# Delta rule: values copied by VectorE in the first slot, small levels in 64x64 blocks from the second slot on

**Profile.** How to read it: one execution, slowest core, us unless ns; L and a number is a source line. 1 busy time by engine, 2 the same in 40 slices (tenths; PEclk the granted TensorE clock), 3 DMA queues, 4 the chain that set the end, 5 groups by cost and what they waited for, 6 DMA issues and landing times. The chain is left out here.

```text
span 2667.8 us, 40911 instructions
## 1 busy us (share of the span) xinstructions
PE 2508.5 (94%) x16808; PEld 1266.1 (47%) x16808; DVE 919.3 (34%) x2052; ACT 662.5 (25%) x1377; POOL 248.7 (9%) x241
## 2 busy tenths in 40 slices
PE   7999899899999999999999989998998999999997
PEld 3554686433433334445544444443357654434443
DVE  2657354412211121567553100013526572210004
ACT  4423884410110011333211111112334221111111
POOL 0100364200000000000100000001004110000001
PEclk9999899999999999999999999999998999999999
DMA  8315304899999983101489999996005159999997
GB/s 319 122 41 187 117 11 153 363 386 429 427 430 430 429 332 139 32 0 64 197 342 399 428 428 428 428 423 239 24 1 199 50 225 387 428 427 429 427 429 288
DMA packets 118013, 736.40 MB, mean 276 GB/s; under 512 B 29127, under 2 KB 32483, under 8 KB 78288
## 3 DMA queue, kind: packets, MB, share of 16 engines
q1 hardware_dynamic: 106656, 703.78, 64.6%
q0 software_dynamic: 7488, 29.10, 2.7%
q10 hardware_dynamic: 3696, 1.06, 0.2%
HBM read 708.11 MB, written 32.55 MB: 278 GB/s over the span
## 5 line engine op out<-in xcount | busy, mean ns | idle before, releaser
L2695 PE MATMUL bank<-ring,expert_in 128*64 128x512 f32 (+1 forms) x1840 | 445.3, 613 | 36.4 <-DMA ring<-in_moe_w_up_dram 17.3
L2695 PEld LDWEIGHTS bank<-ring,expert_in 128*64 128x64 f32 (+1 forms) x1840 | 140.3, 132 | 266.9 <-issue 266.7
L2713 PE MATMUL bank<-ring,hidden_T 128*64 128x512 f32 (+1 forms) x896 | 228.5, 597 | 4.7 <-ACT hidden_T L2571 2.7
L2422 DVE TENSOR_TENSOR hidden<-silu_gate,bank 128x512 f32<-128x512 f32 x32 | 33.8, 1056 | 550.9 <-PE bank L2695 450.8
L1989 PE MATMUL bank<-ring,expert_in 128*64 128x512 f32 x768 | 169.8, 598 | 4.8 <-DMA ring<-in_w_gate_dram 4.8
L2666 PE MATMUL bank<-onehot,x_part 128*128 128x128 bf16 x2880 | 170.5, 219 | 0.0
L2666 PEld LDWEIGHTS bank<-onehot,x_part 128*128 128x128 bf16 x2880 | 163.4, 98 | 1.9 <-issue 1.6
L2695 PE MATMUL bank<-home,expert_in 128*64 128x512 f32 (+1 forms) x320 | 114.1, 599 | 13.0 <-DMA ring<-in_moe_w_up_dram 11.2
L2713 PEld LDWEIGHTS bank<-ring,hidden_T 128*64 128x64 f32 (+1 forms) x896 | 67.6, 129 | 105.5 <-issue 99.8
L686 PE MATMUL bank<-home,ring 128*128 128x512 f32 (+1 forms) x320 | 111.7, 508 | 1.8 <-PEq L216 1.8
L3750 PE MATMUL bank<-x_cols,ring 128*128 128x512 f32 x256 | 111.5, 593 | 1.3 <-PEq L216 1.3
(11 more groups left out here) (720 smaller groups left out, 3951.7 us busy)
## 6 DMA issues: line engine op xcount, KB each, us to landing
ring<-in_moe_w_gate_dram SPq DMA_DIRECT2D x48, 2048.0 KB, 24.4
ring<-in_moe_w_down_dram SPq DMA_DIRECT2D x44, 2048.0 KB, 27.9
ring<-in_moe_w_up_dram SPq DMA_DIRECT2D x42, 2048.0 KB, 27.4
ring<-in_w_gate_dram SPq DMA_DIRECT2D x24, 2048.0 KB, 23.0
ring<-in_w_up_dram SPq DMA_DIRECT2D x24, 2048.0 KB, 20.9
ring<-in_w_down_dram SPq DMA_DIRECT2D x24, 2048.0 KB, 26.4
ring<-in_w_mod_dram SPq DMA_DIRECT2D x12, 2048.0 KB, 10.8
home<-in_moe_w_gate_dram SPq DMA_DIRECT2D x8, 2048.0 KB, 18.3
```

Of the source, the lines that this page charges most:

```text
L2695: mm = pe.matmul(B[2 + 2 * part][rows, :], xe[:, c, rows], ws[e](c), start=(c == 0), stop=(c == NC - 1))
L2713: mm = pe.matmul(B[6 + b][rows, :], hT[:, c, rows], ws[e](c)[:, b * COLS:(b + 1) * COLS], start=(c == 0), stop=(c == NF - 1))
```

**Starting point.**

| | before |
|---|---|
| time, median of 3 runs (lowest to highest) | 2669.92 us (2668.04 to 2674.45) |
| profiled execution: time, span | 2669.59 us, 2667.8 us |
| busy: PE, DVE, ACT, POOL | 2508.5, 919.3, 662.5, 248.7 us |
| delta-rule stage in the trace | about 270.9 to 438.5 us of the span |
| mean granted TensorE clock | 0.978 |

**Computes.**

```
A   = beta * (K K^T) * exp(-|g_i - g_j|), strictly triangular     128 x 128
U   = (I + A)^-1
v'  = U (beta * V - beta * exp(g) * K S)
out = (Q * exp(g)) S + (Q K^T * exp(-|g_i - g_j|), triangular) v'
S   = exp(g_last) * S + (K * exp(g_last - g))^T v'
```

**Patch.** In the first slot the turned values are copied by VectorE and the turned keys by ScalarE: of 12 copies each engine has six, with a semaphore for each. From the second slot on ScalarE cuts two 64x64 diagonal blocks instead of four 32x32 ones. GpSimd multiplies them with masks 64 wide that are loaded at the start, in two operations (the first level's, then levels 1 to 4). TensorE makes the first product of levels 1 to 4 with two 64x64 blocks per head instead of four 32x32 ones. VectorE adds the two halves of the first level's matrix before it subtracts. The masked matrices of levels 1 to 4 lie in other memory, and the load of z starts in the fifth slot instead of the first.

```diff
--- before.py
+++ after.py
@@ -1035,8 +1035,17 @@
                 out.append(a.rearrange("p (a b c) -> p a b c", a=shape[0], b=shape[1]) if len(shape) == 3 else a.rearrange("p (a b) -> p a b", a=shape[0]))
             return out
 
-        masks = [small_masks[:, d, :, :] for d in range(2)]
-        ALs, ACs = two_small(LS, HEADS, SM), two_small(HEADS, SM)
+        masks = two_small(LS, 1, 2 * SM)
+        firsts, ACs = two_small(HEADS, 2 * SM), two_small(HEADS, 2 * SM)
+
+        def later_levels(s, d):
+            if s <= NTC:
+                a = oacc[:, 2 * d:2 * d + 2, :]
+            elif s < LAST:
+                a = (kT, vT)[d][:, 0:NTC, :]
+            else:
+                a = m.ring[:, 0, 2 * d * W4:(2 * d + 2) * W4].rearrange("p (c f) -> p c f", c=2)
+            return a.rearrange("p c f -> p (c f)").rearrange("p (a b c) -> p a b c", a=LS - 1, b=HEADS)
         Uc, Vc = ([two_small(HEADS, SM) for _ in range(2)] for _ in range(2))
         Vq, Qs = two_small(HEADS, 2 * SM), two_small(HEADS, 2 * SM)
         ident, own_half = two_small(HEADS, SM)
@@ -1050,9 +1059,11 @@
             "prepared", "kk_done", "qk_done", "x_ready", "exp_ready", "egb_ready", "kk_taken", "kk_kept", "kept_weighed", "qk_taken", "qg_ready", "attn_ready")
         (tables_made, halves_made, cut_out, al_ready, q_done, qs_ready, uq_done, first_ready, inv_ready, inv_order, half_spread, rest_spread, far_spread) = sem(
             "small_tables", "own_halves", "blocks_cut_out", "al_ready", "q_done", "qs_ready", "uq_done", "first_ready", "inverse_ready", "inverse_order", "half_spread", "rest_spread", "far_spread")
-        (turned, copied, past_done, past_scaled, vb_made, vb_ready, vn_done, vn_ready, sm_done, out_done, state_ready, state_order, first_kept) = sem(
-            "kv_turned", "kv_copied", "past_done", "past_scaled", "vb_made", "vb_ready", "vn_done", "vn_ready", "state_sum_done", "out_done", "state_ready", "state_order", "first_kept")
+        copied = sem("keys_copied", "values_copied")
+        (turned, past_done, past_scaled, vb_made, vb_ready, vn_done, vn_ready, sm_done, out_done, state_ready, state_order, first_kept) = sem(
+            "kv_turned", "past_done", "past_scaled", "vb_made", "vb_ready", "vn_done", "vn_ready", "state_sum_done", "out_done", "state_ready", "state_order", "first_kept")
         gb_here = sem(*[f"gate_rows_here{i}" for i in range(4)])
+        masks_here = sem("wide_masks_here")
         z_here, y_here, z_ready, o_added, o_squared, o_rooted, o_inverse, inner_scaled, inner_ready, outer_scaled, outer_ready, y_turned, y_copied = sem(
             "z_here", "y_here", "z_ready", "o_added", "o_squared", "o_rooted", "o_inverse", "inner_scaled", "inner_ready", "outer_scaled", "outer_ready", "gdn_turned", "gdn_copied")
         inner_tiles, outer_tiles = (1, 2), (NT - 1, 0)
@@ -1066,7 +1077,6 @@
         kept_block = lambda i: heads3(m.ring[:, 0, :][:, i * W4:(i + 1) * W4])
         KK = lambda c: kept_block(c - NTC) if c >= NTC else front["kept"][c]
         kw = lambda s, d: AD[s % 2][d] if s else front["key_weights"][d]
-        levels = lambda s, d: ALs[d] if s else front["levels"][d]
         QM = lambda s, d: masked_queries[d] if s in FRESH else kept_block(NT + 2 * (s - NT) + d)
         later = lambda s: LAST + NTC - s
         flat = lambda a: a[:, :, :].rearrange("p h f -> p (h f)")
@@ -1101,12 +1111,12 @@
                         src = S["gates"].rearrange("r t -> (r t)")[r * P:(r + HEADS) * P]
                         sp.dma_start(flat(gb[s % 2][d]), src.partition_broadcast(P)).then_inc(gb_here[2 * (s % 2) + d], 16)
 
+                for d, first in enumerate(("lower0", "upper0")):
+                    at = len(CONST_NAMES) + SEG_NAMES.index(first)
+                    for i in range(2):
+                        sp.dma_start(masks[d][quad(i), :, 0, :], m.const_dram[quad(i), at:at + LS, quad(i)]).then_inc(masks_here, 16)
                 for s in range(1, 4):
                     gate_rows(s)
-                sp.wait_ge(prepared, 2 * NTC)
-                for t in range(NT):
-                    sp.wait_ge(m.z_parked[t], 16)
-                    sp.dma_start(z(t), S["z"][:, t, :]).then_inc(z_here, 16)
                 gate_rows(4)
                 for d in range(2):
                     sp.wait_ge(q_done, step(0, NL, d) + 1)
@@ -1114,6 +1124,10 @@
                 sp.wait_ge(m.mod_stored, 16)
                 m.load_until(sp, m.out1[1] + 1)
                 gate_rows(5)
+                for d in range(2):
+                    sp.wait_ge(q_done, step(LAST - 1, LS - 1, d) + 1)
+                for t in range(NT):
+                    sp.dma_start(z(t), S["z"][:, t, :]).then_inc(z_here, 16)
                 sp.wait_ge(prepared, 2 * CHUNKS)
                 sp.dma_start(cols[:, 0:HEADS, :], S["y"]).then_inc(y_here, 16)
                 sp.wait_ge(y_here, 16)
@@ -1148,10 +1162,8 @@
 
                 def prepare(s):
 
-                    if s < NTC:
-                        pool.wait_ge(copied, 2 * NTC)
-                    else:
-                        pool.wait_ge(copied, 2 * CHUNKS)
+                    for c in copied:
+                        pool.wait_ge(c, NTC if s < NTC else CHUNKS)
                     for d in range(2):
                         if s >= 2:
                             pool.wait_ge(sm_done, 2 * (s - 2) + d + 1)
@@ -1170,8 +1182,18 @@
                     pool.wait_ge(cut_out, 2 * (s - 1) + d + 1)
                     if s > 1:
                         pool.wait_ge(q_done, step(s - 1, LS - 1, d) + 1)
-                    pool.tensor_tensor(ALs[d], ACs[d].unsqueeze(1).to_broadcast([P, LS, HEADS, SM]),
-                                       masks[d].unsqueeze(2).to_broadcast([P, LS, HEADS, SM]), ALU.mult).then_inc(al_ready, 1)
+                    if s == 1 and d == 0:
+                        pool.wait_ge(masks_here, 64)
+                        for t in range(NT):
+                            pool.wait_ge(m.z_parked[t], 16)
+                    if s == NTC + 1:
+                        pool.wait_ge(prepared, 2 * NTC)
+                        pool.wait_ge(vb_made, 2 * NTC)
+                    if s == LAST:
+                        pool.wait_ge(kept_weighed, kept_at(LAST, 1))
+                    pool.tensor_tensor(firsts[d], ACs[d], masks[d][:, 0, :, :].to_broadcast([P, HEADS, 2 * SM]), ALU.mult)
+                    pool.tensor_tensor(later_levels(s, d), ACs[d].unsqueeze(1).to_broadcast([P, LS - 1, HEADS, 2 * SM]),
+                                       masks[d][:, 1:, :, :].to_broadcast([P, LS - 1, HEADS, 2 * SM]), ALU.mult).then_inc(al_ready, 1)
 
                 def queries(s):
 
@@ -1222,7 +1244,7 @@
                     c = chunks_in_turn[j // 2]
                     to = m.psum[(1, 4, 2, 5)[j % 4]]
                     if j >= 4:
-                        pe.wait_ge(copied, j - 3)
+                        pe.wait_ge(copied[j % 2], j // 2 - 1)
                     for h in range(HEADS):
                         mm = pe.transpose(to[:, h * P:(h + 1) * P], qkv[:, 4 + 4 * (j % 2) + h, AT(c):AT(c) + P], m.c("ident"))
                     mm.then_inc(turned, 1)
@@ -1255,9 +1277,12 @@
                         pe.wait_ge(far_spread, 2 * s + d + 1)
                     out = small_bank(d, 0, SM if L <= LS else 2 * SM)
                     for h in range(HEADS):
-                        if L < LS:
+                        if L < LS and s:
+                            for a in (quad(0), quad(1)):
+                                mm = pe.matmul(out[a, h, :], later_levels(s, d)[a, L - 1, h, :], Uc[s % 2][d][a, h, :], start=True, stop=True)
+                        elif L < LS:
                             for b in range(P // SM):
-                                mm = pe.matmul(out[blk(b), h, :], levels(s, d)[blk(b), L, h, :], Uc[s % 2][d][blk(b), h, :], start=True, stop=True)
+                                mm = pe.matmul(out[blk(b), h, :], front["levels"][d][blk(b), L, h, :], Uc[s % 2][d][blk(b), h, :], start=True, stop=True)
                         elif L == LS:
                             for p in range(2):
                                 a, b = row_of(d, p), col_of(d, p)
@@ -1306,7 +1331,8 @@
                     pe.wait_ge(rest_spread, k + 1)
                     pe.wait_ge(inv_ready, made(s, NL, d) + 1)
                     if s == 0:
-                        pe.wait_ge(copied, 2 * CHUNKS)
+                        for c in copied:
+                            pe.wait_ge(c, CHUNKS)
                     for h in range(HEADS):
                         mm = pe.matmul(bank(d, 1)[:, h * P:(h + 1) * P], U[d][:, h, :], vb[s % 2][d][:, h, :], start=True, stop=True)
                     mm.then_inc(vn_done, 1)
@@ -1420,13 +1446,13 @@
 
                 def gates_of_queries(s, d):
                     act.wait_ge(gb_here[2 * (s % 2) + d], 16 * ((s + 1) // 2))
-                    act.wait_ge(copied, 2 * CHUNKS)
+                    for c in copied:
```

(30 more changed lines are left out.)

**Predicted.** The prediction took TensorE to set the delta-rule stage's pace from the second slot on, and ScalarE in the first. Its terms, +7.0 - 3.7 + 1.2 = +4.5 us, gave 2674 us, range 2668 to 2680.

**Outcome.** About level: a run takes 0.32% more time than it did.

| | before | changed |
|---|---|---|
| time, median of 12 runs | 2670.39 us | 2675.73 us |
| lowest | 2665.25 us | 2670.58 us |
| highest | 2674.45 us | 2717.44 us |
| profiled execution: span | 2667.8 us | 2673.7 us |
| delta-rule stage, first small product to the next stage's first product | 167.41 us | 169.93 us |

The changed kernel is slower. The ratio is 1.0032, with a 95% interval of 1.0017 to 1.0047. Three of the changed kernel's 12 runs took 2707 to 2717 us; the ratio leaves out the longest two, and the third lifts it above the ratio of the medians, 1.0020. The median lies inside the forecast range. By the medians the change stays within 0.3%, as was forecast with 0.74; by the ratio it lies just beyond, where the forecast had put 0.20.

The account below looks back on a forecast made before the run.

Parts of the forecast that it names:

- The first product would cost 0.37 us more in 18 to 20 levels: Small levels from the second slot on, TensorE: 64x64 form takes 1.12 us instead of 0.75, +6.7 to +7.4 us.
- The rival that the 64x64 form costs nothing: Small levels' first product: wider form adds no time, leaving first-slot gain and some ScalarE time, 2666 us; no separate chance.
- Copies and cut: Mainly first slot, ScalarE: six copies go to VectorE and the cut has two pieces, together -3.5 to -3.8 us.
- the first slot's gain: First slot, where ScalarE sets the pace: 2.5 us shorter.
- Longer masking: End of first slot: GpSimd masks 1,280 elements instead of 640, VectorE waits and has one more operation, about +1.2 us.
- The later load of z hides: Load of z, moved later: claimed to add no time.
- The stage's time goes into the end one for one: Delta-rule stage, not covered by weight loads: each us gained or lost there changes the whole time equally.

**Why the prediction came out near the measured time, and which steps of it were wrong.**

Forecast was 2674 us (2668 to 2680); measured were 2675.73 against 2670.39. The direction and the size are right, but the sum came out through errors that cancelled, and that is luck.

The main cause of the slowdown is the first product of the small levels in the later slots. With 64x64 instead of 32x32 blocks it takes 1.12 us instead of 0.75 on the engine that sets the pace there, and the level 4.28 us instead of 3.91. In the last four of the six slots this comes to 5.3 us in the traces. Of these, 3.1 us came back in the second slot, at whose end the kernel before runs at half clock and the changed one does not. The second cause was in no step of the forecast: four mask loads were put ahead of the gate rows in the queue, and TensorE waited 3.23 us behind them. So the first slot, which was to get some 2.5 us shorter, took 27.07 us against 26.72. With the gate rows loaded first it took 25.29 us, and the kernel 2670.9 us. In the traces the whole stage grew by 2.5 us, the medians by 5.3; where the rest arises is not shown.

Point by point:

- **The first product would cost 0.37 us more in 18 to 20 levels, +6.7 to +7.4 us.** The term is right for the level: the levels of the last three slots cost 4.2 us more together. As a term of the sum it is too large. The step that failed is the assumption that the rest of the stage would keep its clock. The kernel before runs at 0.53 of full clock from 320 to 330 us; all five profiles with 32x32 products have such a stretch (0.51 to 0.74), and three of four with 64x64 products have none (1.00). The second slot went from 28.3 to 25.2 us. What the form costs over the whole kernel is known only roughly. With nothing else changed on a kernel with the copies moved it was +3.5 us; taken out of the changed kernel it gave 4.2 us; taken out of the kernel with the gate rows first it gave nothing, and the time rose by 1.5 us. None of the three is clear of the spread of the runs. The rival that the 64x64 form costs nothing has its mechanism wrong, as the level is 0.37 us longer; part of the cost came back by another way, the clock.
- **Copies and cut: -3.5 to -3.8 us, of which the copies about -2.7.** The copies moved to VectorE alone gave -4.4 us by the medians (2665.1 against 2669.5, with an interval that reaches from -0.3 to -6.4), 2.5 us in the stage and 1.8 us in the first slot. This is right in kind. The cut in two pieces took 0.82 us instead of 1.25 in the traces; it was not tried alone. In the changed kernel the wait for the gate rows took back the first slot's gain.
- **Longer masking: +1.2 us, at the end of the first slot.** In the changed kernel TensorE waits 0.74 us for VectorE there, and 1.11 us with the gate rows loaded first, so place and size are about right. With the masking done twice and only the copies moved besides, the kernel took 2667.6 us, 2.3 us more than without; but in its trace TensorE has no such wait, and runs at half clock for some 17 us of the first slot, so these 2.3 us cannot be put down to the masking. VectorE's subtraction beside GpSimd took 1.01 us where the same operation takes 0.29 alone. "GPSIMD Engine Reference" of the Trainium skill, Specifications, says that GpSimd shares its SBUF interfaces with VectorE and gets in the way of instructions with two SBUF inputs. By that rule the trace agrees: it is the operations with both operands in SBUF that grow, while subtractions with one operand in PSUM keep 0.25 to 0.29 us.
- **The later load of z hides.** It does: in kernels with the 64x64 form the last slot is 42.77 us both with the late load and with the early one.
- **Left out: the queue.** In the changed kernel ScalarE waited 1.84 us for gate rows, and TensorE 3.23 us behind it. I read the diff's new loads only for what they feed, not for what they push back. Loading the gate rows first took 1.8 us off the first slot, 2.1 us off the stage and 3.9 us off the median; the last is no clear difference from the first two.
- **The stage's time goes into the end one for one.** This is not shown: the two profiled executions are 2.5 us apart at the end of the stage, 0.6 us the other way round at 1028 us, and 5.9 us apart at the end.

Added up by the medians: -4.4 (copies) + 3.5 (product form) + 2.3 (masking twice) + 3.9 (order of the loads) = +5.3 us, as measured. That the sum is so exact is chance, with some 2 us on each term, the cut left out, and a term for the masking that its trace does not bear out. One kernel doesn't fit it: gate rows first together with 32x32 products should have been 2.1 us under the kernel before and was 2.9 us over it, with half clock from about 279.5 to 296.5 us and again from 320 to 330 us in its profile.

What is shown is that the form costs 0.37 us per level, and that the half clock at the end of the second slot goes with the 32x32 form in all but one of the nine profiles. It is not shown why, but TensorE's gaps are a lead. In all five profiles with 32x32 products a gap of 1.4 to 2.0 us lies just ahead of that half clock (317.4 to 319.4 us in the kernel before; 323.2 to 324.7 with the copies alone, where the half clock comes 4 us later too). In the three with 64x64 products that keep full clock, the gaps there are 1.0 us at most. The half clocks of the first slot also begin within 2.5 us of the end of a gap of 1.1 to 3.2 us. A gap alone does not decide it: with the gate rows first TensorE had one of 1.57 us up to 278.4 us and kept full clock until about 288 us; with the 32x32 products besides, one of 1.34 us up to 278.2 us was followed by half clock from about 279 us. The gap was not taken away by itself, so the cause stays open. "TensorE: Matmul & The Clock Gate" of the Trainium skill, Part 1, says that the engine has the levels 1.2 and 2.4 GHz and that it is activity that releases the lower one. The traces agree on the levels, 0.50 and 1.00. On the release one trace does not agree: in the changed kernel with all copies on ScalarE the engine was busy in all of each 10 us from 290 to 340 us and stayed at 0.50, and the measurement decides.

**What to carry to other kernels.**

Where TensorE has no gaps in a chain, count its time by the records of the same tile form in the same trace, not by the number of instructions: half as many products in 64x64 form took 1.5 times as long as in 32x32 form. A new load at the head of a queue is a change to everything behind it, so look for who waits for the next item in that queue. In a stage of small products, compare the granted clock of each stretch between the kernels before a difference is put down to the instructions that changed, and try one part at a time on an otherwise unchanged kernel.

**What the hardware showed unexpectedly.**

- TensorE, f32, moving 32 columns: 64 records of 32x32 over four row blocks took 0.75 us, 32 records of 64x64 over two took 1.12 us, at full clock. At half clock the latter took 1.92 us, in the profile of the changed kernel with all copies on ScalarE.
- A mask of 640 elements cost GpSimd 1.54 us, 256 cost 0.73 and 1024 cost 2.36. VectorE's f32 subtraction of 128x128 elements with both operands in SBUF took 0.29 us alone and 1.01 us beside it in the changed kernel.
- Once at half clock after the wait of 3.21 us in the first slot, one execution (64x64 products, all copies on ScalarE, 2693 us) stayed there for some 58 us (levels of 7.7 us), with TensorE busy for all of each 10 us stretch from 290 to 340 us. Its stage was 20 us longer than that of the changed kernel.
- The four kernels with 64x64 products took 2687 to 2732 us in 11 of their 48 runs; the five with 32x32 products never took more than 2679 us in 132 runs. The medians hide this. Only the one long run above has a trace, so the reason for the others is open.
